# Expert rows reordered inside a 128-row unit, and the two experts of a pair exchanged

### What does this kernel compute?

```python
p_group = softmax(xt @ w_group + b_group)          # 4 groups, the best one is taken
e_sel   = (xt @ w_router + b_router) of that group # 8 experts in it
e_val, e_idx = top_k(softmax(e_sel), 2)            # two experts for each token
h   = silu(xt @ w_e1[e]) * (xt @ w_e3[e])          # 1024 -> 256, for each of 32 experts
out = out + (h * combine) @ w_e2[e]                # 256 -> 1024
y   = layer_norm(ALPHA * x1 + out)
```

### What does the change do?

The one-hot matrix of rows is no longer compared with 0, 1, 2, ... 127 but with a permuted list `irow`. In it, partition `32a + 4b + c` holds row `32a + b + 8c`: the first eight rows of an expert go to partitions 0, 4, 8, ... 28, the next eight to 1, 5, ... 29, and so on, within each group of 32 partitions. And `base_of`, the half of the unit in which an expert's rows begin, is now the upper half for the expert of a pair that has more rows (a place from 6 to 15), and the lower one for the expert with fewer (16 and up); the order of the two in the stream of weights is exchanged with it. Single-expert units start at row 0 as before, and the three pairs of the first six experts stay as they were. `irow` is bf16 where the list before was fp32, and two lists are now made in one buffer, one after the other, on GpSimd at the start of the kernel.

```diff
-        STREAM += [("rank", N_SOLO + _n), ("rank", N_SOLO + N_PAIR + _n)]
+        STREAM += [("rank", N_SOLO + N_PAIR + _n), ("rank", N_SOLO + _n)]
...
+        irow = sb("irow", [128, CAP], BF16)
...
-            dve.tensor_scalar(base_of[:, N_FIXED:], late[:, :], float(HALF), None, ALU.mult)
+            dve.scalar_tensor_tensor(base_of[:, N_FIXED:], place[:, N_FIXED:], float(N_SOLO), late[:, :], ALU.is_ge, ALU.subtract)
...
-            ins = dve.tensor_tensor(e32[:, 2], half("rank", 0, 128, 160).rearrange("p (t e) -> p t e", t=NT),
-                                    base_of[:, :].unsqueeze(1).to_broadcast([128, NT, NE]), ALU.add)
+            ins = dve.scalar_tensor_tensor(e32[:, 2], base_of[:, :].unsqueeze(1).to_broadcast([128, NT, NE]), float(HALF),
+                                           half("rank", 0, 128, 160).rearrange("p (t e) -> p t e", t=NT), ALU.mult, ALU.add)
...
-            dve.tensor_tensor(SLOT_ROW[:, :, :, :].rearrange(pairs_of), iota[:, 0:CAP].unsqueeze(1).to_broadcast([128, 2 * NT, CAP]),
+            dve.tensor_tensor(SLOT_ROW[:, :, :, :].rearrange(pairs_of), irow[:, :].unsqueeze(1).to_broadcast([128, 2 * NT, CAP]),
                               along(flat(slot[:, 0]), CAP), ALU.is_equal)
...
-                pool.memset(base_of[:, e:e + 1], float(HALF * (e % 2)))
+                pool.memset(base_of[:, e:e + 1], float(e % 2))
...
-            pool.tensor_copy(iota[:, :], iota_i[:, :])
+            link(pool.tensor_copy(iota[:, :], iota_i[:, :]))
             pool.tensor_copy(icol[:, :], icol_i[:, :])
-            pool.tensor_copy(tie[:, :], tie_i[:, :])
+            pool.iota(iota_i[:, 0:CAP], pattern=[[32, 4], [1, 8], [8, 4]], base=0, channel_multiplier=0)
+            link(pool.iota(iota_i[:, CAP:CAP + NE], pattern=[[-1, NE]], base=NE - 1, channel_multiplier=0))
+            pool.tensor_copy(irow[:, :], iota_i[:, 0:CAP])
+            pool.tensor_copy(tie[:, :], iota_i[:, CAP:CAP + NE])
```

More of the change, by code:

```diff
@@ L164, in program @@
         icol = sb("icol", [128, NCOL])
-        tie_i = sb("tie_i", [128, NE], I32)
+        irow = sb("irow", [128, CAP], BF16)
         tie = sb("tie", [128, NE])
@@ L1688, in _ @@
             pool.iota(icol_i[:, :], pattern=[[1, NCOL]], base=-(N_FIXED // 2), channel_multiplier=0)
-            pool.iota(tie_i[:, :], pattern=[[-1, NE]], base=NE - 1, channel_multiplier=0)
             for e in range(N_FIXED):
-                pool.memset(base_of[:, e:e + 1], float(HALF * (e % 2)))
+                pool.memset(base_of[:, e:e + 1], float(e % 2))
                 pool.memset(col_of[:, e:e + 1], float(e // 2 - N_FIXED // 2))
```

### Where does the old version spend its time?

The page is one execution under the profiler, slowest core; times in us unless marked ns, Lnnn a source line. Parts: engine busy times, 40 slices in busy tenths (PEclk is TensorE's granted clock), DMA queues, the critical chain, the costliest instruction groups (busy, mean ns, idle before and its releaser), DMA issues.

```text
span 941.9 us, 11982 instructions
## 1 busy us (share of the span) xinstructions
PE 839.7 (89%) x4780; PEld 610.6 (65%) x4780; DVE 352.7 (37%) x584; ACT 223.6 (24%) x396; POOL 185.2 (20%) x171
## 2 busy tenths in 40 slices
PE   6999999999999999999999999937999988978900
PEld 6999975775786999999999944533344433433300
DVE  4899995645465201110111113362111111101158
ACT  5123220545443522222222200131111111101110
POOL 4000001000501344334333323212111111110000
PEclk9999999999999999999999999957999999999955
DMA  8432125011100452222232098463999999997362
GB/s 322 133 82 90 51 66 192 1 45 45 46 1 1 156 202 79 90 79 79 79 92 88 1 380 314 151 259 117 421 424 421 423 423 423 421 409 321 115 232 78
DMA packets 34282, 173.20 MB, mean 184 GB/s; under 512 B 7616, under 2 KB 8176, under 8 KB 25904
## 3 DMA queue, kind: packets, MB, share of 16 engines
q1 hardware_dynamic: 28160, 161.12, 44.7%
q0 software_dynamic: 6064, 11.29, 3.3%
HBM read 163.99 MB, written 18.87 MB: 194 GB/s over the span
## 4 chain that ended last, share of the span: by engine, by line
PE 79%; DMA 13%; DVE 5%; issue 1%; ACT 1%; SPq 0%; POOLq 0%; ACTq 0%; DVEq 0%
PE PS L645 36%; DMA expert<-in_w_e 11%; PE PS L939 9%; PE PS L827 7%; PE PS L628 5%; PE PS L959 4%; PE PS L740 3%; PE PS L708 2%; PE PS L725 2%; PE PS L688 1%; PE PS L658 1%; DVE x_tiles L1633 1%; PE PS L794 1%; PE PS L894 1%; PE PS L848 1%
## 5 line engine op out<-in xcount | busy, mean ns | idle before, releaser
L645 PE MATMUL PS<-x_hi,w_hi 128*128 128x288 f32 (+2 forms) x656 | 141.9, 298 | 8.9 <-DVE x_lo L1256 8.4
L939 PE MATMUL PS<-expert,moe_tmp 128*64 128x512 f32 (+1 forms) x512 | 140.4, 620 | 8.0 <-DMA expert<-in_w_e 6.7
L645 PE MATMUL PS<-x_hi,w_lo 128*128 128x288 f32 (+2 forms) x656 | 141.7, 298 | 0.0
L645 PE MATMUL PS<-x_lo,w_hi 128*128 128x288 f32 (+2 forms) x656 | 141.5, 298 | 0.0
L455 POOL TENSOR_TENSOR w_lo<-raw_ring,w_hi 128x1024 fp32r<-128x1024 f32 (+1 forms) x34 | 72.4, 2130 | 219.2 <-ACT w_hi L1022 219.2
L645 PEld LDWEIGHTS PS<-x_hi,w_hi 128*128 128x128 f32 x656 | 106.4, 191 | 9.0 <-POOL w_lo L455 8.4
L1022 ACT ACTIVATE w_hi<-raw_ring 128x1024 fp32r<-128x1024 f32 (+1 forms) x57 | 57.1, 1001 | 214.5 <-PE PS L645 210.2
L645 PEld LDWEIGHTS PS<-x_hi,w_lo 128*128 128x128 f32 x656 | 106.4, 191 | 0.0
L645 PEld LDWEIGHTS PS<-x_lo,w_hi 128*128 128x128 f32 x656 | 106.3, 191 | 0.0
L939 PEld LDWEIGHTS PS<-expert,moe_tmp 128*64 128x64 f32 (+1 forms) x512 | 49.9, 152 | 85.3 <-issue 83.4
L1273 DVE SCALAR_TENSOR_TENSOR conv_z<-attn_tmp,wdw,conv_z 128x576 f32<-128x576 f32 x120 | 89.6, 812 | 0.3
(11 more groups left out here) (255 smaller groups left out, 1057.1 us busy)
## 6 DMA issues: line engine op xcount, KB each, us to landing
expert<-in_w_e SPq DMA_DIRECT2D x32, 2048.0 KB, 30.3
expert<-in_w_e SPq DMA_DIRECT2D x32, 1024.0 KB, 31.0
raw_ring<-in_w_gate_t SPq DMA_DIRECT2D x24, 512.0 KB, 3.4
raw_ring<-in_w_glu_t SPq DMA_DIRECT2D x8, 512.0 KB, 4.8
raw_ring<-in_w_como_t SPq DMA_DIRECT2D x8, 512.0 KB, 3.5
heads<-in_w_out SPq DMA_DIRECT2D x1, 4096.0 KB, 15.1
x_rows<-x_tiles SPq DMA_DIRECT2D x8, 512.0 KB, 4.2
expert_out<-expert_rows SPq DMA_DIRECT2D x8, 512.0 KB, 7.1
```

What stands on the lines that cost most here:

```text
L645: mm = pe.matmul(half(name, s, 128, cols[s]), w[:, n % 2, at + 128 * k:at + 128 * k + 128], x[:, k, t0[s]:t0[s] + cols[s]], start=(k == 0 ...
L939: mm = pe.matmul(PS[r0:r0 + nr, 2, :].rearrange("p (s f) -> p s f", s=2), xgT[:, k, r0:r0 + nr], w13[s % NB][:, :, k, :], start=(k == 0), ...
```

### What were the times without the change?

| what | value |
| --- | --- |
| median of three runs | 948.53 us (948.2 to 948.66) |
| the profiled execution | 943.63 us, its span 941.9 us |
| TensorE matmuls | 839.7 us, 89% of the span |
| VectorE, ScalarE, GpSimd | 37%, 24%, 20% of the span |
| DMA | 173.20 MB, mean 184 GB/s |
| DMA queue that carries the weights (q1) | 161.12 MB, 44.7% of the 16 DMA engines' span |
| DMA queue that carries the gathers and scatters (q0) | 11.29 MB, 3.3% |

### Did it help?

Run time went down by 1.3%.

The changed kernel takes 935.25 us (median of four runs, 930.38 to 942.21) against 948.6 us before: ratio 0.9867, 95% interval 0.9821 to 0.9913, a gain of 0.9% to 1.8%. Bytes, packets and matmuls are the same (173.20 MB in 34282 packets, 4780 matmuls).

A forecast was written before the change was run, and what follows sets the result against it. The prediction took saturated DMA engines, with TensorE waiting for weights, to bound the expert part; some 60% of 16.4 us of waits, 9.5 us, off 948.6 us, with other terms under 1 us, gave 939 us, range 932 to 947.

The forecast's parts named there:

- Where the DMA bounds the kernel: Expert part, 643 to 895 us: TensorE works off loaded weights first, then DMA engines saturate from 727 to 854 us, 420 GB/s.
- uneven engines: Last 41 us of the expert part: 19 us of DMA work drawn out; evenly spread, late loads land earlier by part of 22 us.
- The cap by the waits: Expert part: gain capped by TensorE's 16.4 us of waits for weights; some 60% of them, 9.5 us, taken as gain.
- The way to the other side: Expert part: 420 GB/s is a limit common to all engines, landings stay, time 948.5 us; within 0.2% given 0.15.
- Shorter gathers and new VectorE operations: Shorter gathers and new VectorE and GpSimd operations were estimated to count for under 1 us.

### Why the prediction came out right, and where one term was short

**The main cause.** Gathered and scattered rows of 4 KB share the DMA engines with the stream of weights, and the partitions that the rows lie in decide how long TensorE waits for weights. The reading that fits every run is that the partition of a row picks its engine, and that a weight load has landed when its slowest engine has brought its part. Before, rows lay in order from the first partition of a half, and the single-expert units and the larger expert of each pair both began in the lower half, so a few engines carried more than their share, and TensorE waited for those while others had run dry. The change moves no byte away; it deals the rows out more evenly. The waits for weights fell from 16.4 to 7.9 us, the expert part from 257.6 to 244.2 us, and the kernel from 948.6 to 935.25 us.

**What shows it.** Two kernels differ from the changed one, with its 244.2 us, in nothing but the list of 128 row numbers: with rows in order and the larger expert still in the upper half the expert part took 247.6 us; with a list that fills partitions 0 to 3, then 32 to 35, then 4 to 7, and so on, 260.4 us, more than before the change. With the spreading alone it took 251.1 us, and with only the order of the weight loads exchanged 257.2 us, no different from the kernel before.

The Trainium skill, "DMA: Bandwidth & Descriptors", section "The descriptor swizzle", has one engine serve four neighbouring partitions and the four that lie 32 further on, eight engines to each half of 128, in a plain transfer to 128 partitions. The list that crowds the rows was made from that statement, taken to hold for gathers and scatters too, and the trace agrees: 260.4 us where rows in order took 247.6 us. By that map of the Trainium skill and the row counts that the reference's router gives, the busiest engine carries this many of the 1152 rows (an estimate; an even share is 72):

| kernel | busiest engine, rows | expert part, us | waits for weights, us | ratio of times |
| --- | --- | --- | --- | --- |
| both parts of the change | 86 | 244.2 | 7.9 | 0.9867 |
| exchange alone | 101 | 247.6 | 9.2 | 0.9924 |
| spreading alone | 113 | 251.1 | 12.9 | 0.991 |
| before | 136 | 257.6 | 16.4 | 1 |
| order of the loads alone | 136 | 257.2 | 16.4 | 1.0041 |
| crowding list with the exchange | 152 | 260.4 | 18.3 | 1.0025 |

The expert part and the waits rise with that number in every step, the expert part by (260.4 - 244.2) / (152 - 86) = 0.25 us per row; the ratios of the times, whose intervals overlap for most neighbours, do not order every pair. For comparison, 8 KB per row there and back at 424 / 16 = 26.5 GB/s for one engine is an estimate of 0.31 us. With eight neighbouring partitions to an engine instead, the busiest would carry 152 rows before, with the exchange alone and with the crowding list alike (an estimate from the same counts); these three took 257.6, 247.6 and 260.4 us. The Trainium skill, "DMA: Bandwidth & Descriptors", section "Why a DMA increments its semaphore by 16 and not by 1", says that only the full count means that all data has landed; the uneven ends of the DMA traces agree with loads that wait for their slowest engine, but no run here shows a single engine's finish.

**Where the DMA bounds the kernel: right.** The forecast had TensorE work off loaded weights first, then wait for saturated engines, and read uneven engines out of the last 41 us, where the DMA engines' mean share was 0.47. After the change that share was 0.74. Little time was lost in that tail itself, though, where TensorE was busy for 39.98 of 41 us; most was lost in the saturated stretch ahead of it, which went from 127 to 115.4 us.

**The cap by the waits: one term was missing.** The forecast took some 60% of the 16.4 us of waits for weights as the gain, 9.5 us, with 16.4 us as the most that there was to gain, and 939 us as the time. The waits fell by 8.5 us, close to that; no row gave the 60%, so that closeness is in part luck. But the matmuls themselves took 4.9 us less (207.7 instead of 212.6 us), because the granted clock was 0.99 and 1.00 in the last two stretches, where it had been 0.96: before, after a wait of 2.58 us, the next product took 8.78 us at a granted clock of 0.57 in its first 4 us, and 7.09 us in the changed kernel after a wait of 1.67 us. Four waits had such a slowed product behind them before, one after. The forecast put nothing on this, so 16.4 us was not the most that there was to gain. With 8.5 + 4.9 = 13.4 us the time is 3.75 us below the forecast and inside its range of 932 to 947 us, which was wide enough for the missing term.

**The way to the other side: refuted.** A limit common to all engines would have left the time at 948.5 us. The rate in the saturated stretch did stay (420 and 424 GB/s), as the forecast said. But the waits for weights did not stay, with the same bytes at the same rate: 7.9 us, not 16.4.

**Shorter gathers and new VectorE operations, put at under 1 us: no part in it.** The first gather, the only one that TensorE waits for, took 4.03 us in the chain of waits both before and after, and the comparison with the list 1.49 us in both.

### What carries over to other kernels?

Where a stream of large loads saturates the DMA engines, look at how it ends: a share that sags to a half while loads are still landing was here the sign that other traffic loaded some engines more than others. That traffic took 9.6% of the engines' time in the saturated stretch, and dealing it out better was worth 13.4 of 257.6 us. Here it was gathers and scatters with many skipped rows; a permutation of the rows, in a table that is built anyway, cost nothing (the comparison with the list took 1.49 us before and after). And price a wait of TensorE with the slower matmuls behind it: here 8.5 us of waits brought 4.9 us more.

### What did the runs show of the hardware that was not expected?

The granted clock can fall for many microseconds in one execution and not in another at the same place. Both kernels leave TensorE busy for only 2.48 of the 4 us from 238 us on, where attention scores begin. Of the kernel before (first fence) the next 4 us were run at the full clock, of the changed one (second fence) at half, and it stayed at half until 258 us:

```profile
238.00:242.00 4.00, 2.48 (x19) 2.01 (x18) 0.87 (x3) 2.46 (x7) 1.98 (x1) 1.00 0.42 133
242.00:246.00 4.00, 3.79 (x34) 3.60 (x33) 2.52 (x11) 2.32 (x11) 3.84 (x5) 1.00 0.44 135
```

```profile
238.00:242.00 4.00, 2.48 (x12) 1.43 (x11) 0.58 (x2) 2.37 (x6) 1.26 (x1) 0.95 0.33 128
242.00:246.00 4.00, 4.00 (x21) 4.00 (x21) 1.59 (x6) 1.45 (x7) 3.84 (x5) 0.50 0.42 139
...
254.00:258.00 4.00, 4.00 (x20) 3.73 (x19) 2.50 (x6) 1.14 (x5) 0.00 (x0) 0.50 0.00 0
```

In the changed kernel's profile this stretch cost about 8 us (the 1728 matmuls that follow it in the chain began at 315.64 us, not 307.75). The other 4 of the 12 us by which the expert part began later were lost just ahead of it, at the router: two groups of 16 of its matmuls took 3.60 us each at the lower clock, where the kernel before took 1.95 us. The kernel with the spreading alone had the same fall in its profile; those with the exchange alone, the crowding list and the order of the loads alone had none. The one with the crowding list has the instructions of the changed kernel but for the numbers of one list, so no instruction of the change explains the fall; what sets it off is open. Whether it is also why the times of one and the same kernel spread so far here (939.78 to 957.4 us for the kernel before) is not shown, as one execution of each is profiled. It is a reason to read the expert part by itself, which separates what the times leave overlapping.
